# A seven-product FFN with hand-ordered engines: the weight sums in another order, one PSUM copy behind the hidden copies

## The chip, the core and the metric

One core of a Trainium2 chip runs the whole program. The metric is the device time of one execution in microseconds; the kernel before takes 1995.21 us (median of three, 1994.94 to 1995.54). The core has TensorE (PE in the profile; its weight loads are PEld), VectorE (DVE), ScalarE (ACT), GpSimd (POOL) and SyncE (SP), which here only issues DMAs. The engines run their own instruction streams and meet only at semaphores: an instruction counts a semaphore up when it ends, and another engine's stream stops at a wait until the count is reached.

## What is computed

Two layers of a streaming encoder over 640 tokens (512 of a prompt, 8 streams of 16), `D_MODEL` 1024, `D_FF` 2816, all in float32. Each layer is

```
x += 0.5 * SwiGLU_1(RMSNorm(x))
x += Mixer(RMSNorm(x))
x += 0.5 * SwiGLU_2(RMSNorm(x))
def swiglu(h, w_gate, w_up, w_down):
    return (jax.nn.silu(h @ w_gate) * (h @ w_up)) @ w_down
```

so there are four FFNs (ffn0 to ffn3 in the kernel), an attention-and-convolution mixer after ffn0 and a pooling mixer after ffn2. The change touches only the FFNs.

## The kernel before

Float32 precision is made of three fast matmuls: each operand is split into a high part (`fp32r`, a copy on ScalarE) and a low part (operand minus high, a subtraction on VectorE), and `w_hi*v_hi + w_hi*v_lo + w_lo*v_hi` is summed in PSUM (lines 882 to 884).

Each FFN handles its 22 hidden chunks of 128 columns in groups of 4, 6, 6 and 6. The first group is computed plainly. From there on every "step" is a 2x2 block product done with seven products instead of eight (Strassen-Winograd). `STEPS` has 26 steps for an FFN: six hidden chunks of group 1, four output steps of group 1 (an output step is two 128-column tiles of `w_down`), six chunks and four output steps of group 2, and six chunks of group 3, whose output is done plainly. Over the program they are numbered `s`, 26 to an FFN: in ffn1 group 1 has the chunks s = 26 to 31 and the output steps 32 to 35, group 2 the chunks 36 to 41. Groups 1 and 2 are called `SEVEN`; there are eight such groups in the program.

The weights of a step land in `in_raw` as four blocks, `raw[0]`, `raw[1]` (gate tile) and `raw[2]`, `raw[3]` (up tile). GpSimd makes four sums from them (`weight_sum`, line 2376; two instructions for a sum): `raw[2] += raw[3]`, `sums0 = raw[2] - raw[0]`, `sums1 = raw[3] - sums0`, `sums2 = raw[1] - sums0`. `sum_done` counts them. A step's weights are then split in four parts, each one ScalarE copy (`fast_high`, line 1284) and one VectorE subtraction (`fast_low`, line 1736, instruction line 1739): part 1 is `raw[0]`, `raw[1]`; part 2 is `raw[2]` (already summed) and `raw[3]`; part 3 is `sums0`, `sums1`; part 4 is `sums2`. `fast_split` counts the low parts.

TensorE's seven products are called slots 0 to 6, 12 matmuls of 320 columns each in a chunk step. Its order in a step s is: slot 0 of s, slot 3 of s-1, slot 4, slot 1, slot 5 of s-1, slot 2, slot 6. Slot 3 adds onto the PSUM bank in which slot 2 stands, so it first waits until ScalarE has copied slot 2's value out (`in_product`, line 903: `copy_done`). In an output step it waits in the same way for VectorE's `fold` of slot 2 (`fold_product`, `fold_done`). Slots 2 and 3 of a chunk read the `mix_hi` operands, slots 0, 1, 4, 6 read `xg_hi`; slot 3 of an output step reads `ht_hi`.

ScalarE's order in a chunk step is written out in `in_step` (line 1383) and VectorE's in the function of the same name (line 1927). `copy` (line 1355, instruction line 1364) takes slot 0, 2 or 4 out of PSUM. In groups 1 and 2 the hidden values need more work. Where the chunk behind (i-1) is even, VectorE makes a difference in PSUM (line 1888) and ScalarE copies its high part (`upper_split`, instruction line 1368); where it is odd, VectorE makes three hidden sums (line 1898), whose high parts ScalarE copies (`hidden_sum`, instruction line 1373). Below, a step is called even when i-1 is even (i = 1, 3, 5) and odd when i-1 is odd (i = 2, 4). VectorE then adds slot 6 (`gate_high`, instruction line 1859), and slot 4 of the next step waits for that.

SyncE loads a step's two tiles (`load_step`, line 637) once `in_free` says that the buffer of two steps ago is read.

## Time and profile before

| | |
|---|---|
| median of 3 runs | 1995.21 us |
| the profiled execution | 1995.21 us, span 1993.4 us |
| TensorE busy | 1982.4 us (99%) |
| VectorE busy | 1426.7 us (72%) |
| ScalarE busy | 930.7 us (47%) |
| GpSimd busy | 896.7 us (45%) |
| DMA | 165.28 MB, mean 83 GB/s |

The span runs from the first to the last instruction; the execution's time holds 1.8 us more around it. A TensorE instruction's row overlaps its neighbours', since matmuls are pipelined (0.31 us each, one started about every 0.147 us), so a busy share of 99% can hide short waits: they show as a larger distance between two starts.

### The profile page before, as it was taken

Reading aid. Unit: us, or ns where it says so; the run is one execution under the profiler, and the core shown is the slowest. Engines: PE = TensorE matmul, PEld = TensorE weight load, DVE = VectorE, ACT = ScalarE, POOL = GpSimd, SP = SyncE. Lnnn points to the kernel's source line nnn. Section 1 sums busy time; section 2 is a strip of 40 time slices with the busy share of each in tenths; the row PEclk is TensorE's granted clock in tenths of the full one; section 3 lists DMA queues with packets and bytes.
Section 4 is the critical chain, followed back from the end, with each engine's and each line's share of the span. In section 5 each row is a group of like instructions: output and inputs, shape, how many; then the busy total and the mean of one; then the engine's idle time right before and its main releaser. Section 6 shows DMA issues by size and latency. Waiting matters only on the chain.

```text
span 1993.4 us, 35197 instructions
## 1 busy us (share of the span) xinstructions
PE 1982.4 (99%) x13462; PEld 1956.8 (98%) x13462; DVE 1426.7 (72%) x2327; ACT 930.7 (47%) x1642; POOL 896.7 (45%) x979
## 2 busy tenths in 40 slices
PE   9999999999999999999999999999999999999998
PEld 8999999999999999999999999999999999999998
DVE  5778687664866667878767668778767866878665
ACT  6354454543434435445455345454545535455443
POOL 2556666602000055576650336665721355666640
PEclk9999999999999999999999999999999999999999
DMA  6232324323222223232432222323332222232412
GB/s 163 72 85 71 100 70 117 101 62 92 65 64 65 62 66 85 80 91 69 117 101 80 59 64 75 96 80 91 101 108 69 70 58 82 77 99 64 122 38 85
DMA packets 312853, 165.28 MB, mean 83 GB/s; under 512 B 15539, under 2 KB 310271, under 8 KB 312688
## 3 DMA queue, kind: packets, MB, share of 16 engines
q1 hardware_dynamic: 307840, 157.31, 28.4%
q0 software_dynamic: 2672, 4.65, 1.0%
q8 instruction: 109, 1.79, 0.4%
q10 hardware_dynamic: 2176, 1.07, 0.2%
q14 instruction: 56, 0.46, 0.1%
HBM read 159.01 MB, written 4.00 MB: 82 GB/s over the span
## 4 chain that ended last, share of the span: by engine, by line
PE 85%; DVE 7%; issue 2%; DMA 2%; ACT 2%; POOL 1%; SPq 0%; ACTq 0%; DVEq 0%
PE psum L882 16%; PE psum L883 16%; PE psum L884 15%; PE psum L733 12%; PE psum L734 11%; PE psum L735 11%; DVE in_lo L1739 3%; DMA in_raw<-in_ffn_w_up 2%; ACT in_hi L1295 1%; DVE f_lo L1907 1%; DVE psum L1898 1%; POOL sums L2379 1%; PE psum L1182 1%; DVE ht_lo L1903 0%; PE psum L1077 0%
## 5 line engine op out<-in xcount | busy, mean ns | idle before, releaser
L2379 POOL TENSOR_TENSOR sums<-in_raw,sums 128x256 f32<-128x256 f32 (+1 forms) x416 | 433.7, 1071 | 12.1 <-DVE in_lo L1739 3.9
L2379 POOL TENSOR_TENSOR sums<-in_raw 128x256 f32<-128x256 f32 (+1 forms) x208 | 185.1, 910 | 437.3 <-DVE in_lo L1739 385.0
L882 PE MATMUL psum<-xg_hi,in_hi 128*128 128x320 f32 x1152 | 356.8, 310 | 1.8 <-DVE psum L1859 1.8
L883 PE MATMUL psum<-xg_lo,in_hi 128*128 128x320 f32 x1152 | 356.0, 309 | 0.0
L884 PE MATMUL psum<-xg_hi,in_lo 128*128 128x320 f32 x1152 | 355.9, 309 | 0.0
L1739 DVE TENSOR_TENSOR in_lo<-in_raw,in_hi 128x1024 fp32r<-128x1024 f32 (+1 forms) x208 | 274.8, 1322 | 47.5 <-ACT in_hi L1295 47.2
L882 PE MATMUL psum<-mix_hi,in_hi 128*128 128x320 f32 x864 | 267.8, 310 | 0.0
L884 PE MATMUL psum<-mix_hi,in_lo 128*128 128x320 f32 x864 | 267.0, 309 | 0.0
L883 PE MATMUL psum<-mix_lo,in_hi 128*128 128x320 f32 x864 | 267.0, 309 | 0.0
L1295 ACT ACTIVATE in_hi<-in_raw 128x1024 fp32r<-128x1024 f32 (+1 forms) x208 | 205.0, 991 | 116.5 <-PE psum L884 115.1
L733 PE MATMUL psum<-xg_hi,in_hi 128*128 128x320 f32 x800 | 252.3, 315 | 0.9 <-DVE in_lo L1780 0.7
L735 PE MATMUL psum<-xg_hi,in_lo 128*128 128x320 f32 x800 | 247.2, 309 | 0.0
L734 PE MATMUL psum<-xg_lo,in_hi 128*128 128x320 f32 x800 | 247.1, 309 | 0.0
L1295 ACT ACTIVATE in_hi<-sums 128x1024 fp32r<-128x1024 f32 (+1 forms) x208 | 154.9, 790 | 151.3 <-PE psum L884 124.2
L882 PEld LDWEIGHTS psum<-xg_hi,in_hi 128*128 128x128 f32 x1152 | 216.2, 188 | 3.9 <-DVE psum L1859 3.9
L883 PEld LDWEIGHTS psum<-xg_lo,in_hi 128*128 128x128 f32 x1152 | 216.3, 188 | 0.0
L884 PEld LDWEIGHTS psum<-xg_hi,in_lo 128*128 128x128 f32 x1152 | 216.2, 188 | 0.0
L1739 DVE TENSOR_TENSOR in_lo<-sums,in_hi 128x1024 fp32r<-128x1024 f32 (+1 forms) x208 | 190.0, 944 | 30.0 <-ACT in_hi L1295 27.5
L733 PE MATMUL psum<-f_hi,f_out_hi 128*128 128x320 f32 x640 | 198.7, 311 | 0.3
L734 PE MATMUL psum<-f_lo,f_out_hi 128*128 128x320 f32 x640 | 197.7, 309 | 0.0
L735 PE MATMUL psum<-f_hi,f_out_lo 128*128 128x320 f32 x640 | 197.7, 309 | 0.0
L2379 POOL TENSOR_TENSOR in_raw<-in_raw 128x256 f32<-128x256 f32 (+1 forms) x208 | 168.4, 829 | 21.6 <-DMA in_raw<-in_ffn_w_gate 21.6
(267 smaller groups left out, 4502.9 us busy)
## 6 DMA issues: line engine op xcount, KB each, us to landing
in_raw<-in_ffn_w_gate SPq DMA_DIRECT2D x87, 512.0 KB, 5.1
in_raw<-in_ffn_w_up SPq DMA_DIRECT2D x86, 512.0 KB, 4.0
in_raw<-in_ffn_w_down SPq DMA_DIRECT2D x64, 384.0 KB, 4.1
out_raw<-in_ffn_w_down SPq DMA_DIRECT2D x32, 384.0 KB, 3.6
out_raw<-in_ffn_w_down SPq DMA_DIRECT2D x32, 256.0 KB, 2.9
in_raw<-in_mix_w_in SPq DMA_DIRECT2D x14, 512.0 KB, 4.6
out<-y_nat SPq DMA_DIRECT2D x5, 512.0 KB, 3.4
in_raw<-in_mix_w_in SPq DMA_DIRECT2D x8, 256.0 KB, 4.6
```

The lines of the kernel that those rows point to most:

```text
L733: pe.matmul(dst, w_hi, v_hi, start=first, stop=False)
L734: pe.matmul(dst, w_hi, v_lo, start=False, stop=False)
L735: return pe.matmul(dst, w_lo, v_hi, start=False, stop=last)
L882: pe.matmul(dst, w_hi[:, k], v_hi, start=k == 0 and slot in (0, 1, 4), stop=False, skip_group_check=True)
L883: pe.matmul(dst, w_hi[:, k], v_lo, start=False, stop=False, skip_group_check=True)
L884: end = pe.matmul(dst, w_lo[:, k], v_hi, start=False, stop=k == wide - 1, skip_group_check=True)
L1182: last = pe.matmul(dst[:, at:at + matrix.shape[1]], rows, matrix, start=(q == 0), stop=(q == len(parts) - 1), skip_group_check=True)
L1295: act.activation(split_target(in_hi, s, part), split_source(s, part), ACT.Copy).then_inc(fast_hi, 1)
L1739: dve.tensor_tensor(split_target(in_lo, s, part), split_source(s, part), split_target(in_hi, s, part).bitcast(F32), ALU.subtract).then_inc ...
L1898: dve.tensor_tensor(hidden_sum_source(t), a, b, ALU.subtract).then_inc(tsum_done, 1)
L1907: dve.tensor_tensor(f_lo[:, i, cols(half)], src, f_hi[:, i, cols(half)].bitcast(F32), ALU.subtract).then_inc(hidden_lo, 1)
L2379: last = pool.tensor_tensor(to[:, part], a[:, part], b[:, part], op)
```

## The change

Three edits in one. GpSimd makes `sums1` first and straight from the weights (`raw[0] - raw[2]`, the same value), then `raw[2] += raw[3]`, then `sums0`, then `sums2`; a sum that reads or overwrites what its forerunner touched waits for it. So `sum_done` for part 2 is the step's second sum and no longer its first. SyncE waits for all four sums of the buffer's old step before either tile is loaded, and loads the gate tile first. On ScalarE the copy of slot 2 stands behind the copies of the hidden values of an even or odd step.

```diff
@@ in_free
-                eng.wait_ge(sum_done, 4 * s + 4 - tile)
+                eng.wait_ge(sum_done, 4 * s + 4)
@@ load_step
-                for t in (1, 0):
-                    in_free(sp, number, t)
+                in_free(sp, number)
+                for t in range(2):
@@ fast_high
-                    act.wait_ge(sum_done, 4 * s + {2: 1, 3: 3, 4: 4}[part])
+                    act.wait_ge(sum_done, 4 * s + part)
@@ in_step of ScalarE
-                if not last:
-                    copy(s, fast, 2)
                 if even:
                     upper_split(index, g, i - 1)
                 if odd:
                     hidden_sum(index, g, pair, 2)
+                if not last:
+                    copy(s, fast, 2)
@@ block_and_weight_sums
-                    weight_sum(raw[2], raw[2], raw[3], ALU.add, width)
                     if i == 0:
                         pool.wait_ge(block_lo, 7 * index + BLOCKS.index("B21") + 1)
                     if s:
                         pool.wait_ge(fast_split, 4 * (s - 1) + 3)
+                    weight_sum(sums[:, 1], raw[0], raw[2], ALU.subtract, width)
                     pool.wait_ge(sum_done, 4 * s + 1)
+                    weight_sum(raw[2], raw[2], raw[3], ALU.add, width)
+                    pool.wait_ge(sum_done, 4 * s + 2)
                     weight_sum(sums[:, 0], raw[2], raw[0], ALU.subtract, width)
-                    pool.wait_ge(sum_done, 4 * s + 2)
-                    weight_sum(sums[:, 1], raw[3], sums[:, 0], ALU.subtract, width)
+                    pool.wait_ge(sum_done, 4 * s + 3)
```

TensorE's and VectorE's streams are the same in both. ScalarE in an even step of a `SEVEN` group, before: a part 2 copy (`in_hi`), the lower hidden copy (`f_hi`), the copy of slot 2 (`t_51`), the upper hidden copy, then the SiLU of the high gate (line 1349).

```order
L1295 ACTIVATE in_hi<-in_raw 128x1024
L1368 ACTIVATE f_hi<-psum 128x320
L1364 ACTIVATE t_51<-psum 128x320
L1368 ACTIVATE f_hi<-psum 128x320
L1349 ACTIVATE psum<-psum 128x320
```

The same place now:

```order
L1295 ACTIVATE in_hi<-in_raw 128x1024
L1368 ACTIVATE f_hi<-psum 128x320 x2
L1364 ACTIVATE t_51<-psum 128x320
L1349 ACTIVATE psum<-psum 128x320
```

The copy of slot 2 stands behind the upper hidden copy. In an odd step, before:

```order
L1295 ACTIVATE in_hi<-in_raw 128x2x512
L1368 ACTIVATE f_hi<-pair_low 128x320
L1364 ACTIVATE t_51<-psum 128x320
L1373 ACTIVATE ht_hi<-psum 128x320
L1349 ACTIVATE psum<-psum 128x320
```

and now:

```order
L1295 ACTIVATE in_hi<-in_raw 128x2x512
L1368 ACTIVATE f_hi<-pair_low 128x320
L1373 ACTIVATE ht_hi<-psum 128x320
L1364 ACTIVATE t_51<-psum 128x320
L1349 ACTIVATE psum<-psum 128x320
```

Here it stands behind the copy of the third hidden sum (`ht_hi`). GpSimd for one chunk step, before:

```order
L2379 TENSOR_TENSOR in_raw<-in_raw 128x256 [waits in_landed0]
L2379 TENSOR_TENSOR in_raw<-in_raw 128x256
L2379 TENSOR_TENSOR sums<-in_raw 128x256 [waits sum_done,fast_split]
L2379 TENSOR_TENSOR sums<-in_raw 128x256
L2379 TENSOR_TENSOR sums<-in_raw,sums 128x256 [waits sum_done]
L2379 TENSOR_TENSOR sums<-in_raw,sums 128x256
L2379 TENSOR_TENSOR sums<-in_raw,sums 128x256 [waits fast_split]
L2379 TENSOR_TENSOR sums<-in_raw,sums 128x256
```

and now:

```order
L2379 TENSOR_TENSOR sums<-in_raw 128x256 [waits fast_split,in_landed0]
L2379 TENSOR_TENSOR sums<-in_raw 128x256
L2379 TENSOR_TENSOR in_raw<-in_raw 128x256 [waits sum_done]
L2379 TENSOR_TENSOR in_raw<-in_raw 128x256
L2379 TENSOR_TENSOR sums<-in_raw 128x256 [waits sum_done]
L2379 TENSOR_TENSOR sums<-in_raw 128x256
L2379 TENSOR_TENSOR sums<-in_raw,sums 128x256 [waits fast_split,sum_done]
L2379 TENSOR_TENSOR sums<-in_raw,sums 128x256
```

The wait for `fast_split` (the part 3 low split of the step before) stood ahead of the step's second sum and stands ahead of its first now, and the sum that part 2 needs is the second instead of the first.

## Rows read from the trace of the kernel before

**Rows 1.** The page: busy time, share of the span and instructions of each engine.

```profile
PE 1982.4 (99%) x13462; PEld 1956.8 (98%) x13462; DVE 1426.7 (72%) x2327; ACT 930.7 (47%) x1642; POOL 896.7 (45%) x979
```

**Rows 2.** TensorE's waits over the whole program: engine line waited for, total, times, longest.

```profile
PE psum L882 <- DVE psum L1859: 1.8, 8, 0.2
```

**Rows 3.** TensorE's timeline, slot 3 of even step 27: start, length, line, tiles.

```profile
775.56 0.31 PE L882 MATMUL psum<-mix_hi,in_hi 128*128 128x320 f32 x1
```

**Rows 4.** ScalarE's timeline, the same stretch.

```profile
770.62 1.06 ACT L1295 ACTIVATE in_hi<-in_raw 128x1024 fp32r<-128x1024 f32 x1 [0.41 <-PE psum L884]
...
772.24 0.44 ACT L1364 ACTIVATE t<-psum 128x320 f32<-128x320 f32 x1
774.09 0.44 ACT L1368 ACTIVATE f_hi<-psum 128x320 fp32r<-128x320 f32 x1 [1.41 <-DVE psum L1888]
```

**Rows 5.** VectorE's timeline, the same stretch.

```profile
771.71 1.35 DVE L1739 TENSOR_TENSOR in_lo<-in_raw,in_hi 128x1024 fp32r<-128x1024 f32 x1
...
773.56 0.50 DVE L1888 TENSOR_TENSOR psum<-pair_even,psum 128x320 f32<-128x320 f32 x1
```

**Rows 6.** GpSimd's timeline: what follows two sums in a row, step 27 and 28.

```profile
771.93 1.72 POOL L2379 TENSOR_TENSOR sums<-in_raw,sums 128x256 f32<-128x256 f32 x1
...
783.71 0.74 POOL L2379 TENSOR_TENSOR sums<-in_raw,sums 128x256 f32<-128x256 f32 x1
```

**Rows 7.** TensorE's timeline: slot 3 of odd step 28, then slot 4 of 29.

```profile
787.88 0.31 PE L882 MATMUL psum<-mix_hi,in_hi 128*128 128x320 f32 x1
...
790.59 0.31 PE L882 MATMUL psum<-xg_hi,in_hi 128*128 128x320 f32 x1
```

**Rows 8.** ScalarE's timeline, the same stretch.

```profile
783.96 1.05 ACT L1295 ACTIVATE in_hi<-in_raw 128x1024 fp32r<-128x1024 f32 x1
...
786.35 0.42 ACT L1364 ACTIVATE t<-psum 128x320 f32<-128x320 f32 x1
788.60 0.44 ACT L1373 ACTIVATE ht_hi<-psum 128x320 fp32r<-128x320 f32 x1 [1.83 <-DVE psum L1898]
```

**Rows 9.** VectorE's timeline, the same stretch.

```profile
788.09 0.48 DVE L1898 TENSOR_TENSOR psum<-pair_low,psum 128x320 f32<-128x320 f32 x1
...
789.48 0.49 DVE L1859 TENSOR_TENSOR psum<-psum,t 128x320 f32<-128x320 f32 x1
```

**Rows 10.** TensorE's timeline, slot 3 of odd step 30.

```profile
813.02 0.31 PE L882 MATMUL psum<-mix_hi,in_hi 128*128 128x320 f32 x1
```

**Rows 11.** ScalarE's timeline, the same stretch.

```profile
813.60 0.44 ACT L1373 ACTIVATE ht_hi<-psum 128x320 fp32r<-128x320 f32 x1 [1.70 <-DVE psum L1898]
```

**Rows 12.** GpSimd's timeline at two output steps, steps 33 and 35.

```profile
842.41 1.31 POOL L2379 TENSOR_TENSOR sums<-in_raw,sums 128x192 f32<-128x192 f32 x1
...
861.71 1.72 POOL L2379 TENSOR_TENSOR sums<-in_raw,sums 128x256 f32<-128x256 f32 x1
```

**Rows 13.** VectorE's timeline at the same two.

```profile
842.31 0.95 DVE L1739 TENSOR_TENSOR in_lo<-in_raw,in_hi 128x768 fp32r<-128x768 f32 x1
...
861.47 1.36 DVE L1739 TENSOR_TENSOR in_lo<-in_raw,in_hi 128x1024 fp32r<-128x1024 f32 x1
862.75 1.07 DVE L1925 SCALAR_TENSOR_TENSOR x<-psum,x 128x320 f32<-128x320 f32 x2
```

**Rows 14.** TensorE's timeline, slot 3 of s = 33 and of s = 35.

```profile
844.83 0.31 PE L882 MATMUL psum<-ht_hi,in_hi 128*128 128x320 f32 x1
...
863.75 0.31 PE L882 MATMUL psum<-ht_hi,in_hi 128*128 128x320 f32 x1
```

**Rows 15.** ScalarE's timeline in group 3, s = 48.

```profile
1008.65 0.43 ACT L1364 ACTIVATE t<-psum 128x320 f32<-128x320 f32 x1
```

**Rows 16.** TensorE's timeline, slot 3 of s = 48.

```profile
1011.81 0.31 PE L882 MATMUL psum<-mix_hi,in_hi 128*128 128x320 f32 x1
```

**Rows 17.** One stretch of 100 us: busy us (instructions) by engine, granted clock.

```profile
550.00:650.00 100.00, 100.00 (x683) 95.49 (x683) 63.58 (x151) 41.14 (x94) 1.04 (x2) 1.00 0.23 64
```

**Rows 18.** The page: GpSimd's first sum of each step, and what ended its idle time.

```profile
L2379 POOL TENSOR_TENSOR in_raw<-in_raw 128x256 f32<-128x256 f32 (+1 forms) x208 | 168.4, 829 | 21.6 <-DMA in_raw<-in_ffn_w_gate 21.6
```

More of the change, by code:

```diff
@@ L499, in chunk_of, with in_free @@
             return FAST * index + f - PLAIN
-        def in_free(eng, n, tile=0):
+        def in_free(eng, n):
             old = n - 2
```

## The prediction

> **What bounds the kernel.** I read the page first: TensorE is busy 1982.4 us of a span of 1993.4 us [rows 1]. Next the list of TensorE's waits: in the seven-product steps it has one entry, eight waits for `gate_high` on VectorE, 0.2 us at most [rows 2]. So nothing can be won but short gaps, and everything TensorE is made to wait for is added to the time. The questions are therefore how early each thing stands ready that TensorE needs, and which of them the change makes later. For that I read the timelines of the engines around TensorE in ffn1, group 1, and compared them with TensorE's own starts.
>
> The unit: a stretch without gaps has 683 matmuls in 100 us [rows 17], 0.1464 us each, so a product of 12 takes 1.76 us.
>
> The gap behind the eight waits is seen in odd step 28. Its slot 3 starts at 787.88, and slot 4 of the next step would follow at 787.88 + 1.76 = 789.64. Its second triple starts at 790.59, and a triple takes 0.44, so it effectively began at 790.15: 0.51 us lost [rows 7]. VectorE's `gate_high` starts at 789.48 and ends at 789.97 [rows 9]. Eight of these are 4.1 us, 0.2% of the time: all that a better order could win here.
>
> **ScalarE's moved copy, odd steps.** Before, the copy of slot 2 starts at 786.35 and ends at 786.77; it stands 1.1 us ready ahead of slot 3's start at 787.88. Then ScalarE waits until 788.60 for the third hidden sum, which VectorE ends at 788.09 + 0.48 = 788.57 [rows 7 to 9]. Now the copy stands behind this wait. On one engine the next instruction starts some 0.08 us before the row's end of the one ahead (861.47 + 1.36 = 862.83, next 862.75 [rows 13]), so the copy runs from 788.60 + 0.44 - 0.08 = 788.96 to 789.38, and with 0.03 us for the semaphore (788.57 to 788.60) slot 3 starts at 789.41 instead of 787.88: 1.53 us of wait. It ends at 791.17; `gate_high`, which VectorE reaches at 789.48 in any case, is then no longer late, so the 0.51 us goes. Net +1.02. What is queued behind the copy on ScalarE is the SiLU of the high gate at 790.0, which is not moved. In odd step 30 the hidden sum's copy starts at 813.60, slot 3 at 813.02 [rows 10, 11]: 813.60 + 0.44 - 0.08 + 0.42 + 0.03 = 814.41, a wait of 1.39, and no earlier gap to set against it. VectorE's chain to the hidden sum begins when slot 3 of the step before ends, so a delay does not wear off: it recurs.
>
> **GpSimd's order.** The work per step is the same eight instructions. The first sum now waits for the part 3 low split of the step before; the early sum that used to run ahead of that wait goes. So four sums stand in a row behind it, where three stood and then the next step's first: the same occupation, but the sum for part 2 is ready one place later in the row. Part 3 and part 4 are copied over 4 us after their sums in chunk steps, and I count them at nothing. The added own-engine wait costs about 0.07 us of GpSimd, which idles half the time: nothing.
>
> Part 2 in an even step, s = 27 to 28: ScalarE copied it at 770.62. The second sum of the row ends where the next one starts, 771.93 [rows 6], seen on ScalarE at 772.00: 1.38 us later [rows 4]. Behind it are queued VectorE's part 2 low split (771.71), the lower hidden split and the difference (773.56), and behind that ScalarE's upper hidden copy at 774.09 [rows 4, 5]. This chain is without slack, so it moves to 774.09 + 1.38 = 775.47. With the old ScalarE order that would cost nothing, as the copy of slot 2 was at 772.24 and would be at 773.6, ahead of slot 3 at 775.56 [rows 3]. In the new order it comes last: 775.47 + 0.44 - 0.08 + 0.43 + 0.03 = 776.29, a wait of 0.73. ScalarE's move alone would give 774.91, in time. The two edits cost something in even steps only together. Even steps i = 1 and i = 3 do this; i = 5 is the last chunk, whose copies are not moved. In odd steps ScalarE's part 2 copy starts at 783.96 [rows 8], and the instruction behind the second sum in the row at 783.71, so the sum is ready by 783.8 [rows 6]: nothing.
>
> At the output steps slot 3 waits for VectorE's fold of slot 2, which stands behind the part 2 low split. From step 35 into the next group: the sum is ready at 861.71 [rows 12], ScalarE's copy of 1.06 runs from 861.78 to 862.84, the low split of 1.36 from 862.86 to 864.22 instead of 861.47 to 862.83, and half of the 1.07 us of two folds ends it at 864.22 - 0.08 + 0.5 = 864.64 [rows 13], where slot 3 started at 863.75 [rows 14]: a wait of 0.90 us. Between two output steps the tiles are smaller: 842.41 + 0.07 + 0.85 (1.06 x 768/1024, and a fixed part) + 0.02 + 0.95 - 0.08 + 0.5 = 844.72, against slot 3 at 844.83 [rows 12 to 14]: in time by 0.1.
>
> Group 3 has no hidden sums. Its copy of slot 2 at 1008.65 shifts by up to 1.6 us, to an end at 1010.7, and slot 3 starts at 1011.81 [rows 15, 16]: nothing.
>
> **SyncE.** The up tile is asked for one sum later. Its landing is needed by ScalarE's part 1 copy and by GpSimd's first sum, and the latter moves later itself. GpSimd waited for landings 21.6 us in all [rows 18]; these waits become cover. Cost from 0 to nothing that I can see; I take 0.
>
> **The sum.** For one of the eight groups: 0.73 (i = 1) + 1.02 (i = 2) + 0.73 (i = 3) + 1.39 (i = 4) + 0.90 (into the next group) = 4.77 us. Eight groups: 38.2 us. The profiled execution took 1995.21 us, span 1993.4 and 1.8 around it, and is the median of the runs, so the time is 1995.2 + 38.2 = 2033.4 us.
>
> Bounds. VectorE's part 2 low split takes 1.35 us where it begins as a GpSimd instruction ends, and a GpSimd instruction alone 0.83 [rows 5, 18]; now the split starts inside the third sum. If it has to sit out half of an instruction more, 0.4 us, at the two even places, the group change and the two 0.1 us margins (0.3 late each there), a group costs 4.77 + 1.2 + 0.6 = 6.6 and the time is 2048. If on the other hand the row of sums runs faster, because VectorE stands idle while it waits, the second sum is ready by up to 1 us sooner (its second half takes 1.72 against a mean of 0.83), and even steps and group change cost nothing: the first rival.
>
> A page speaks of this place. The Trainium skill, SBUF — State Buffer (SBUF: two separate sides), says that VectorE with two SBUF inputs and GpSimd exclude each other for a whole instruction. GpSimd's 1.72 beside VectorE's 1.35 [rows 5, 6] fits it. By it the shifted split loses the rest of the GpSimd instruction it runs into, which leans to the upper bound, 2048 instead of 2033.
>
> **Rivals.**
> Only ScalarE's move bites, in the odd steps: 8 x (1.02 + 1.39) = 19.3, so 2014.5 us. For it: 0.73 and 0.90 rest on a sum that might come sooner. Against: the rows of GpSimd that stay are in the same place beside the same VectorE work.
>
> Faster: the gap before slot 4 goes and the new waits don't appear, 8 x 0.51 = 4.1 us, 1991.1 us. That asks the third hidden sum in odd steps to come 1.5 us sooner than at 788.60, so that the copy ends by 787.88. VectorE's chain to it would have to lose its stretching by GpSimd, but GpSimd's sums lie beside it as before. From 0.5 us of that on, it is still slower.
>
> No difference: copy or sum are not needed where I read it, 1995.2 us. Against: line 903 has the wait for the copy as a plain count, and TensorE's stream is the same.
>
> The clock: 16 waits of some 1.5 us make the granted clock fall to the lower level. Priced at one product at half speed for each, 16 x 1.76 = 28 more: 2061 us. Rows 17 show 1.00, the 2.4 GHz level, in a stretch of the mixer where the weight loads are at 95% and short gaps lie between matmuls, so I hold it unlikely. The Trainium skill, TensorE: Matmul & The Clock Gate (Part 1: The HAM clock gate), says that an idle TensorE drops to half; whether it applies at waits this short no row here shows.
>
> **Chances.** The forecast with its bounds 0.80, only the odd steps 0.12, faster 0.03, no difference 0.03, clock 0.02. The range is 2019 to 2048: it leaves out the rivals, 0.2 together, and reaches up to the forecast's upper bound; its low end is where one of the two smaller terms fails in full and the others come out smaller. What this measurement can tell from no change is 0.2%, 4 us: slower by more 0.95, within it 0.03, faster 0.02, since the faster rival lies just at that bound.
>
> **What would show it.** In the profile after: TensorE's list of waits has ScalarE's line 1364 as a new entry with about 32 waits, half of them near 1.5 us and half near 0.7; a second entry for VectorE's line 1925 with 8 waits of about 0.9; the eight for line 1859 are gone. ScalarE's copy (1364) in an odd step directly follows line 1373. GpSimd's busy time stays at 897 us within 15, and DMA wins or loses nothing. If waits on 1364 exist only in odd steps, the sum's readiness was misread; if none exist, the forecast is wrong altogether. Waits for DMA in TensorE's or GpSimd's list would mean that SyncE's edit was priced wrongly.

## The result and the profile after

The changed kernel takes 2046.05 us (median of four runs, 2044.79 to 2048.06) against 1995.32 us for the kernel before in the same session: a ratio of 1.0255, 95% interval 1.0238 to 1.0273. The profiled execution took 2044.41 us, span 2042.5. The forecast was 2033.4 in a range of 2019 to 2048: slower it is, inside the range, but 12.7 us above the number. The page of the kernel after, busy time by engine, then the weight copies of ScalarE and the low splits of VectorE (busy, mean ns | idle before, what ended it):

```profile
PE 1993.6 (98%) x13462; PEld 1957.1 (96%) x13462; DVE 1431.2 (70%) x2327; ACT 927.1 (45%) x1642; POOL 889.3 (44%) x979
...
L1739 DVE TENSOR_TENSOR in_lo<-in_raw,in_hi 128x1024 fp32r<-128x1024 f32 (+1 forms) x208 | 275.7, 1328 | 137.5 <-ACT in_hi L1295 137.5
...
L1295 ACT ACTIVATE in_hi<-in_raw 128x1024 fp32r<-128x1024 f32 (+1 forms) x208 | 204.9, 991 | 223.8 <-POOL in_raw L2379 117.2
```

Against [rows 1] the instruction counts are the same. ScalarE and GpSimd are busy 3.6 and 7.4 us less, VectorE 4.5 us more, and TensorE's matmuls 11.2 us more. On TensorE that is no added work: rows of matmuls overlap, and at each wait they come apart by 0.16 us and the first one behind it is 0.10 longer (both shown below); 40 waits of 0.26 us are 10.4. The weight loads went from 1956.8 to 1957.1 us only. The Trainium skill, Perfetto Trace Analysis (Identifying the Most-Contended Engine), calls the busy share of the weight loads the better measure of TensorE and that of the matmuls a bad one; this trace agrees: the matmuls still show 98% of a span that holds 49 us more of waits, and the weight loads' share fell from 98% to 96%. The second and third line show what the new GpSimd order does to the rest: part 2's sum (`in_raw`) now ends 117 us of ScalarE's idle time, and VectorE's low split waits 137.5 us for ScalarE's copy, where it was 47.2 before.

TensorE's waits in the kernel after: line waited for, total, times, longest.

```profile
PE psum L882 <- ACT t L1364: 33.6, 32, 1.4
PE psum L882 <- DVE x L1925: 7.1, 8, 0.9
```

This is the pattern forecast: 32 waits for ScalarE's copy, 8 for the fold, and the entry of [rows 2] is gone. But the sum, 40.7 us, is less than the 49.2 us by which the profiled time grew. The list of the weight loads closes the gap. The same view for the weight loads, kernel after:

```profile
PEld psum L882 <- ACT t L1364: 42.0, 32, 1.7
PEld psum L882 <- DVE x L1925: 12.8, 24, 1.2
...
PEld psum L882 <- DVE pair_low L1882: 1.8, 12, 0.2
```

and kernel before:

```profile
PEld psum L882 <- DVE psum L1859: 3.9, 8, 0.5
...
PEld psum L882 <- DVE f_lo L1907: 2.5, 8, 0.3
PEld psum L882 <- DVE pair_odd L1865: 1.7, 8, 0.2
```

After, 42.0 + 12.8 + 1.8 = 56.6; before, 3.9 + 2.5 + 1.7 = 8.1. The difference is 48.5 of 49.2 us. It also shows 24 waits for the fold where the matmuls' list has 8.

To place the rest I took the end of each of the 728 products of the seven-product steps in both traces and looked where the distance from one to the next grew. Per group, with the same value in all eight groups within 0.05 us for the large entries:

| place | forecast | measured |
|---|---|---|
| slot 3, even step i = 1 | 0.73 | 0.96 |
| slot 3, odd step i = 2 | 1.53 | 1.67 |
| slot 4 after it (old gap gone) | -0.51 | -0.50 |
| slot 3, even step i = 3 | 0.73 | 0.95 |
| slot 3, odd step i = 4 | 1.39 | 1.67 |
| slot 3 of the last output step | 0.90 | 1.15 |
| slot 3 of the second and third output step | 0 | 0.22 each |
| slot 0 of i = 3 and i = 5 | 0 | 0.16 each |
| slot 5 of i = 5, slot 1 of the first output step | 0 | -0.22, -0.31 |
| sum, and for eight groups | 4.77, 38.2 | 6.15, 49.2 |

TensorE in the kernel after at slot 3 of even step 27, the product of [rows 3]: first the weight loads, then the matmuls (start, length, tiles, idle time before it in brackets).

```profile
787.20 0.19 PEld L884 LDWEIGHTS psum<-xg_hi,in_lo 128*128 128x128 f32 x1
788.35 0.19 PEld L882 LDWEIGHTS psum<-mix_hi,in_hi 128*128 128x128 f32 x1 [0.96 <-ACT t L1364]
...
788.35 0.41 PE L882 MATMUL psum<-mix_hi,in_hi 128*128 128x320 f32 x1 [0.70 <-ACT t L1364]
788.60 0.31 PE L883 MATMUL psum<-mix_lo,in_hi 128*128 128x320 f32 x1
```

And the weight load of slot 3 of step 28 before, whose matmul starts at 787.88 [rows 7]:

```profile
787.73 0.19 PEld L882 LDWEIGHTS psum<-mix_hi,in_hi 128*128 128x128 f32 x1
```

In the stream a weight load starts 0.15 us ahead of its own matmul. The program waits ahead of the product, so the load is held too. After a wait as long as this one both rows start together, and the next matmul follows 0.25 us later instead of 0.15. So a restart costs 0.10 us beyond the lateness of the matmul, and TensorE's own bracket (0.70) understates the loss (0.96) while that of the weight load (0.96) gives it exactly. The Trainium skill, TensorE: Matmul & The Clock Gate (Architectural detail: the array is 16× 32×32, not 1× 128×128), says that TensorE pulls a weight load ahead of matmuls in flight; the 0.15 us agree with it.

The chain that leads there, kernel after, on GpSimd, ScalarE and VectorE:

```profile
781.48 2.42 POOL L2379 TENSOR_TENSOR in_raw<-in_raw 128x256 f32<-128x256 f32 x2
783.98 1.44 POOL L2379 TENSOR_TENSOR sums<-in_raw 128x256 f32<-128x256 f32 x2
...
784.02 1.06 ACT L1295 ACTIVATE in_hi<-in_raw 128x1024 fp32r<-128x1024 f32 x1 [1.89 <-POOL in_raw L2379]
...
785.11 1.39 DVE L1739 TENSOR_TENSOR in_lo<-in_raw,in_hi 128x1024 fp32r<-128x1024 f32 x1 [1.40 <-ACT in_hi L1295]
...
787.00 0.50 DVE L1888 TENSOR_TENSOR psum<-pair_even,psum 128x320 f32<-128x320 f32 x1
...
787.53 0.44 ACT L1368 ACTIVATE f_hi<-psum 128x320 fp32r<-128x320 f32 x1 [2.13 <-DVE psum L1888]
787.87 0.43 ACT L1364 ACTIVATE t<-psum 128x320 f32<-128x320 f32 x1
```

Part 2's sum ends at 783.90, the part 2 copy starts 0.12 us later, and low split, difference and upper hidden copy follow one behind the other. The copy of slot 2 ends at 788.30, where slot 3's matmul was due at 787.50 (a weight load that starts at 787.20, and two more distances of 0.15).

In odd step 28, kernel after:

```profile
801.16 0.48 DVE L1898 TENSOR_TENSOR psum<-pair_low,psum 128x320 f32<-128x320 f32 x1
...
801.67 0.44 ACT L1373 ACTIVATE ht_hi<-psum 128x320 fp32r<-128x320 f32 x1 [2.16 <-DVE psum L1898]
802.01 0.43 ACT L1364 ACTIVATE t<-psum 128x320 f32<-128x320 f32 x1
...
802.49 0.19 PEld L882 LDWEIGHTS psum<-mix_hi,in_hi 128*128 128x128 f32 x1 [1.67 <-ACT t L1364]
```

The copy follows line 1373 directly and ends at 802.44; the slot was due at 800.93.

The clock, a stretch of 100 us of the kernel after (columns as in [rows 17]) with the waits of steps 27 to 30 in it:

```profile
780.00:880.00 100.00, 95.80 (x643) 93.96 (x642) 74.54 (x118) 45.65 (x78) 61.52 (x70) 1.00 0.27 75
```

Granted clock 1.00, the 2.4 GHz level, with TensorE idle up to 1.67 us at a time in its weight loads.

### The profile page after: what moved, and what is told of

It reads as the page before. It is cut to its first block, busy times and chain, and to the rows that moved or that the text cites. A ratio compares the mean times of both kernels' runs of the same rounds, so it can differ in the third digit from the quotient of the medians.

```text
span 2042.5 us, 35204 instructions
## 1 busy us (share of the span) xinstructions
PE 1993.6 (98%) x13462; PEld 1957.1 (96%) x13462; DVE 1431.2 (70%) x2327; ACT 927.1 (45%) x1642; POOL 889.3 (44%) x979
## 4 chain that ended last, share of the span: by engine, by line
PE 75%; DVE 11%; POOL 5%; ACT 4%; issue 3%; DMA 0%; ACTq 0%; SPq 0%; POOLq 0%; DVEq 0%
PE psum L882 13%; PE psum L883 12%; PE psum L884 12%; PE psum L733 12%; PE psum L735 11%; PE psum L734 11%; DVE in_lo L1739 6%; ACT in_hi L1295 3%; POOL in_raw L2379 3%; POOL sums L2379 2%; DVE f_lo L1907 1%; DVE psum L1898 1%; ACT t L1364 1%; PE psum L1182 1%; DVE ht_lo L1903 1%
## 5 line engine op out<-in xcount | busy, mean ns | idle before, releaser
L2379 POOL TENSOR_TENSOR sums<-in_raw 128x256 f32<-128x256 f32 (+1 forms) x416 | 343.4, 845 | 517.6 <-DVE in_lo L1739 446.8
L1739 DVE TENSOR_TENSOR in_lo<-in_raw,in_hi 128x1024 fp32r<-128x1024 f32 (+1 forms) x208 | 275.7, 1328 | 137.5 <-ACT in_hi L1295 137.5
L2379 POOL TENSOR_TENSOR sums<-in_raw,sums 128x256 f32<-128x256 f32 (+1 forms) x208 | 219.6, 1075 | 8.1
L2379 POOL TENSOR_TENSOR in_raw<-in_raw 128x256 f32<-128x256 f32 (+1 forms) x208 | 212.9, 1044 | 8.1
L882 PEld LDWEIGHTS psum<-mix_hi,in_hi 128*128 128x128 f32 x864 | 162.2, 188 | 42.0 <-ACT t L1364 42.0
```

Of the source, the lines that this page charges most:

```text
L882: pe.matmul(dst, w_hi[:, k], v_hi, start=k == 0 and slot in (0, 1, 4), stop=False, skip_group_check=True)
L1739: dve.tensor_tensor(split_target(in_lo, s, part), split_source(s, part), split_target(in_hi, s, part).bitcast(F32), ALU.subtract).then_inc ...
L2379: last = pool.tensor_tensor(to[:, part], a[:, part], b[:, part], op)
```

## The experiments

Theory A of the expectations is the prediction's mechanism with the sizes that the trace after gave: the moved copy waits behind the hidden copies, the shifted part 2 sum does the rest, and a held weight load costs what it is late. The times, against 1995.3 for the kernel before (1995.3 to 1995.4 in each session):

| kernel | us | ratio, 95% interval |
|---|---|---|
| changed kernel | 2046.05 | 1.0255 (1.0238 to 1.0273) |
| ScalarE's move alone | 2013.21 | 1.0088 (1.0074 to 1.0102) |
| GpSimd's order alone | 2012.68 | 1.0086 (1.0072 to 1.0100) |
| SyncE's edit alone | 1994.95 | 0.9997 (0.9988 to 1.0006) |
| copy late in even steps only | 2026.71 | 1.0160 (1.0143 to 1.0177) |
| copy late in odd steps only | 2030.84 | 1.0178 (1.0163 to 1.0193) |
| move alone, an extra short copy in odd steps | 2017.11 | 1.0109 (1.0094 to 1.0124) |
| move alone, two short copies in even steps | 2014.68 | 1.0095 (1.0080 to 1.0110) |
| move alone, three short copies in even steps | 2015.07 | 1.0096 (1.0081 to 1.0112) |
| GpSimd's order, fold first | 1999.74 | 1.0021 (1.0011 to 1.0030) |
| before, `gate_high` first | 1988.25 | 0.9964 (0.9950 to 0.9977) |
| GpSimd's order, fold first, `gate_high` first | 1991.41 | 0.9979 (0.9970 to 0.9989) |

### ScalarE's move alone

```diff
                 if even:
                     upper_split(index, g, i - 1)
                 if odd:
                     hidden_sum(index, g, pair, 2)
+                if not last:
+                    copy(s, fast, 2)
```

(the same two lines gone from ahead of it; GpSimd and SyncE as before)

> The kernel before with ScalarE's move alone (copy of slot 2 behind the hidden copies); GpSimd's and SyncE's order as before. Theory A (a late copy of slot 2 costs in odd steps by itself, in even steps only together with GpSimd's order; each wait costs some 0.15 us more than the copy is late, as TensorE restarts): TensorE's list has 16 waits on line 1364, the two kinds of odd step lose 1.68 and 1.67 us and win back the 0.51 us gap, 8 x 2.85 = 22.8, less a few us for small gaps that close: 2014 to 2019 us. Rival B (the even steps' waits come from ScalarE's move alone): 32 waits, 8 x (2.85 + 1.92) = 38: 2033 us. Rival C (no cost of a restart; what the changed kernel took beyond the forecast is VectorE and GpSimd in each other's way, which this kernel doesn't have): 8 x 2.41 = 19.3 and no wait longer than the copy is late: 2014.5 us, which only the products' own delays can tell from A.

Measured: 2013.21 us (2013.07 to 2013.49). TensorE's waits:

```profile
PE psum L882 <- ACT t L1364: 21.0, 16, 1.4
```

Sixteen waits, all in odd steps: +1.64 at i = 2 and +1.51 at i = 4, with the old gap of 0.5 before slot 4 gone. In even steps the copy is in time, as the forecast had it. The time itself lies 0.8 us under theory A's range and close to rival C's 2014.5, so it does not tell the two apart: small gains of 0.2 us each at slot 5 and slot 1 offset the longer waits. The waits do: they are longer than the copy is late (at i = 2 in step 28 1.64 where the copy ends 1.49 after the matmul's due time), which C excludes, and there are 16 of them, which excludes B.

### GpSimd's order alone

```diff
-                    weight_sum(raw[2], raw[2], raw[3], ALU.add, width)
                     if s:
                         pool.wait_ge(fast_split, 4 * (s - 1) + 3)
+                    weight_sum(sums[:, 1], raw[0], raw[2], ALU.subtract, width)
+                    weight_sum(raw[2], raw[2], raw[3], ALU.add, width)
                     weight_sum(sums[:, 0], raw[2], raw[0], ALU.subtract, width)
```

(cut; its other waits, the old line for `sums1`, which goes, and ScalarE's count for part 2 are as in the change)

> The kernel before with the order of GpSimd's sums alone, and ScalarE's waits that follow from it; ScalarE's order and SyncE's as before. Theory A: no wait on line 1364; 8 waits on VectorE's fold (line 1925) into the next group of 1.15 us, and 0.21 us at each of two output steps: 8 x 1.57 = 12.6, the 0.51 us gap behind gate_high stays: 2007 to 2009 us. Rival B (the sums' order is behind even steps too, whatever ScalarE does): 8 x 1.92 more, 2023 us. Rival D (the order costs nothing by itself): 1995 us.

Measured: 2012.68 us (2011.83 to 2014.00), some 4 us over the expectation. TensorE's waits:

```profile
PE psum L882 <- DVE x L1925: 7.1, 8, 0.9
PE psum L882 <- DVE psum L1859: 2.0, 8, 0.3
PE psum L882 <- DVE pair_low L1882: 1.4, 8, 0.2
```

No wait on line 1364: the later sum does nothing to even steps while the copy keeps its old place. The fold's eight waits cost 1.15 each and the other output steps 0.22. The third line the prediction did not have: slot 0 of i = 3 and i = 5 waits for the hidden values' lower half (`hidden_low`, line 1882, which VectorE does behind its weight splits), +0.26 and +0.44 a group, 5.6 us in all. Three smaller delays add 1.6 us, and slot 5 of i = 5 and slot 1 of the first output step give back 3.0; together these are the 4 us over. In the changed kernel slot 0 waits 0.16 each, probably because TensorE is later there anyway; that was not tested by itself.

Together the two edits alone give 17.9 + 17.4 = 35.3 us of the 50.7. The remaining 15.4 are the even steps in the main, 8 x (0.96 + 0.95) = 15.3; the other differences (slot 0 waits 3.1 us less, i = 4 waits 1.3 more, and the gains at slot 5 count once) nearly cancel. Neither edit alone makes an even step wait for the copy, so the statement that these cost something only together holds.

### SyncE's edit alone

```diff
-                for t in (1, 0):
-                    in_free(sp, number, t)
+                in_free(sp, number)
+                for t in range(2):
```

(and `in_free` waits for all four sums, as in the change)

> The kernel before with SyncE's edit alone: both tiles asked for after the fourth sum, the gate tile first. Theory A: nothing, 1995.3 within 1 us; GpSimd's waits for landings grow by some us. Rival E (the later up tile reaches GpSimd's first sum, and through it part 2): above 1998 us.

Measured: 1994.95 us (1994.61 to 1996.56), no difference, and TensorE's list of waits is that of the kernel before.

### The copy late in even steps only, and in odd steps only

Both from the changed kernel. Even only (odd only has the two conditions exchanged):

```diff
+                if not last and not even:
+                    copy(s, fast, 2)
                 if even:
                     upper_split(index, g, i - 1)
+                    if not last:
+                        copy(s, fast, 2)
                 if odd:
                     hidden_sum(index, g, pair, 2)
-                if not last:
-                    copy(s, fast, 2)
```

> The changed kernel, but the copy of slot 2 stands late in even steps only; in odd steps it is back ahead of the hidden sum's copy. Theory A (even steps need both edits): 16 waits on line 1364 of 0.7 us, each 0.96 us lost, on top of the 17 us that the sums' order cost alone: 17 + 8 x 1.92 = 32, 2024 to 2028 us. Rival B (the even waits come from the odd ones: VectorE pushed late by the odd steps): no waits on 1364, 2012 us.

Measured: 2026.71 us (2026.37 to 2028.87); +0.96 at i = 1 and +1.24 at i = 3, 16 waits on line 1364.

> The changed kernel, but the copy of slot 2 stands late in odd steps only. Theory A: 16 waits on line 1364 of 1.4 us; 1.68 + 1.67 - 0.51 in a group beside the sums' order's own 1.15 + 0.42 and less 0.4 for small gaps that close, 8 x 4.2 = 34, 2027 to 2031 us. With e5 it makes up the changed kernel. Rival B: the even waits are there too, 2044 us.

Measured: 2030.84 us (2030.57 to 2031.22); +1.67 at i = 2 and at i = 4, 16 waits.

Both fit theory A in place and number of the waits, not in every size (it had 0.96 for both even steps), and the parts add: 2026.71 + 2030.84 - 2012.68 (what both share) = 2044.9 against 2046.05. They also place two odd values of the table above. Slot 3 of i = 4 is late by 1.67 with GpSimd's order, whether even steps wait or not, and by 1.51 without it; so 0.16 of it belong to GpSimd's order. The rows show it: the hidden values' low split ahead of that hidden sum (line 1907) takes 0.88 us in the kernel with ScalarE's move alone, and 1.03 with GpSimd's order, as the GpSimd instruction that it meets has 0.67 us left instead of 0.54 (more on this below). And an even step after an odd one that waited waits less (0.95 against 1.24).

### A longer and a shorter cover for the copy

First an extra copy of 192 columns ahead of the late copy in odd steps, from the kernel with the move alone, into PSUM columns that nothing reads:

```diff
+                if slot == 2 and fast % 6 in (2, 4) and fast % 18 < 12:
+                    act.activation(psum[:, 0, HALF:512], psum[:, chain_bank(s, slot), 0:512 - HALF], ACT.Copy)
                 act.activation(second_copy if slot == 4 else first_copy, ...)
```

> The kernel with ScalarE's move alone, and in the 16 odd steps one more short ScalarE copy (192 columns of PSUM, into columns that nothing reads) ahead of the copy of slot 2. Theory A (TensorE starts slot 3 when this copy is done, whatever else): each of the 16 waits grows by the short copy's time less the overlap, about 0.25 us, and nothing else moves: 2013.2 + 4 = 2017 us. Rival G (slot 3 waits for something of VectorE's that comes at the same time): 2013 us.

Measured: 2017.11 us (2016.89 to 2017.44); slot 3 of i = 2 +1.89 instead of +1.64 and of i = 4 +1.76 instead of +1.51. ScalarE's rows in an odd step show what was added:

```profile
794.07 0.44 ACT L1375 ACTIVATE ht_hi<-psum 128x320 fp32r<-128x320 f32 x1 [2.17 <-DVE psum L1900]
794.40 0.33 ACT L1365 ACTIVATE psum<-psum 128x192 f32<-128x192 f32 x1
794.65 0.43 ACT L1366 ACTIVATE t<-psum 128x320 f32<-128x320 f32 x1
```

The extra copy moves the next one by 0.25 us (its row is 0.33 long, but the next starts 0.08 before its end), and TensorE loses 0.25 at each of 16 places: once the copy is the last thing that TensorE waits for, each 0.1 us on ScalarE is 0.1 us of the program. Rival G, that slot 3 really waits for something of VectorE's, would have left 2013 us.

Then the other side: how late may it be before TensorE loses anything? From the kernel with the move alone, short copies ahead of slot 2's copy in the even steps i = 1 and 3, where there was room. Two of 192 columns, and in the second kernel, whose edit this is, 184, 192 and 8:

```diff
+                if slot == 2 and fast % 6 in (1, 3) and fast % 18 < 12:
+                    for bank, low, high in ((0, 320, 504), (1, 320, 512), (0, 504, 512)):
+                        act.activation(psum[:, bank, low:high], psum[:, chain_bank(s, slot), 0:high - low], ACT.Copy)
                 act.activation(second_copy if slot == 4 else first_copy, ...)
```

> The kernel with only ScalarE's copy moved, and in the first and fourth even steps' place (steps i=1 and i=3 of the groups) two extra copies of 192 columns ahead of slot 2's copy; their results are not used. By the rows of the kernel with the move alone the copy now ends some 0.5 us before slot 3's weight load would start (0.33 us an extra copy, end 779.11 moved to about 779.6 or 779.8, weight load 779.68, matmul 779.82). Theory A (the copy is due when the weight load starts): if the copy ends before 779.68, no cost, 2013.2. Theory C (the copy is due when the matmul starts): 2013.2 also. This kernel is the reference for the next one.

> As the kernel with two short copies, and a third of 8 columns behind them, so that slot 2's copy ends between the start of slot 3's weight load and the start of its matmul as they stood. Theory A (due at the weight load): 16 further waits on L1364 in the steps i=1 and i=3, each costing 0.1 to 0.35 us, 2 to 5 us over the kernel with two short copies. Theory C (due at the matmul, the weight load may wait at no cost): no more than 0.5 us over it.

Measured: 2014.68 us (2014.36 to 2014.88) and 2015.07 us (2014.23 to 2015.77), 1.5 and 1.9 over the move alone. Of the 16 places two waited with two copies and one with three, 0.6 to 0.7 us each, at i = 3 of ffn0's first group in both kernels and at step 27 in the one with two copies. They repeat in no other group. In all three VectorE's part 2 low split took 1.77 or 1.78 us, as it met a GpSimd instruction 0.70 us before that one's end (more on this below), where it took 1.35 at i = 3 in the kernel with the move alone and 1.37 at step 27 in the kernel with three copies; at step 27 the upper hidden copy behind it started at 780.31 instead of 779.27. Between the two kernels there is no difference that these runs can tell, which is what theory C had forecast. But the kernel did not put the question as it was meant to: in 15 of its 16 places the load was held by 0.04 us at most, and none of the 0.1 to 0.35 us that theory A had priced came about. The rows of even step 27 in the kernel with three copies show the case with the most delay, 0.03 us. ScalarE's last copy, the weight loads and the matmuls:

```profile
780.11 0.45 ACT L1367 ACTIVATE t<-psum 128x320 f32<-128x320 f32 x1
...
780.43 0.19 PEld L884 LDWEIGHTS psum<-xg_hi,in_lo 128*128 128x128 f32 x1
780.61 0.19 PEld L882 LDWEIGHTS psum<-mix_hi,in_hi 128*128 128x128 f32 x1
...
780.57 0.31 PE L884 MATMUL psum<-xg_hi,in_lo 128*128 128x320 f32 x1
780.72 0.32 PE L882 MATMUL psum<-mix_hi,in_hi 128*128 128x320 f32 x1
```

The copy ends at 780.56, the held load starts at 780.61 where 780.58 was due, and its matmul starts at 780.72, 0.15 after the one before it: on time. A load that starts 0.11 before its matmul's due time is early enough.

What lies between 0.04 and 0.15 is seen in the kernel before, at slot 0 of the second output step (33), first two weight loads and then two matmuls:

```profile
833.93 0.19 PEld L884 LDWEIGHTS psum<-f_hi,in_lo 128*128 128x128 f32 x1
834.17 0.19 PEld L882 LDWEIGHTS psum<-f_hi,in_hi 128*128 128x128 f32 x1
...
834.22 0.37 PE L882 MATMUL psum<-f_hi,in_hi 128*128 128x320 f32 x1
834.42 0.30 PE L883 MATMUL psum<-f_lo,in_hi 128*128 128x320 f32 x1
```

The load is some 0.10 late (834.17 against 834.08). Its matmul is on time at 834.22, 0.15 behind the one before, but its row is 0.37 long and the next follows after 0.20: 0.06 lost. So theory C, that the load may wait at no cost until the matmul is due, is wrong, and theory A holds but for the first 0.04 us: the loss is what the load is late, less 0.04. Two waits of the changed kernel fit: 788.35 against 787.35 due is 1.00 late and cost 0.96, 802.49 against 800.78 due is 1.71 late and cost 1.67. With 0.05 us from the copy's end to the load, the copy is due 0.16 us before slot 3's matmul.

### Two moves on VectorE

The fold of slot 2 ahead of the part 2 low split in the output steps, on top of GpSimd's order:

```diff
+                    fold(index, g, q, 2)
                     fast_low(s + q + 1, 2)
-                    fold(index, g, q, 2)
```

> The kernel with GpSimd's order alone, and on VectorE, at the output steps 1 to 3, the fold of slot 2 ahead of the next step's part 2 low split instead of behind it. Theory A (slot 3 waited for the fold, the fold for the low split, that for ScalarE's copy of part 2, that for the second sum): the eight waits of 0.9 us on line 1925 and the two small ones of a group go, 2012.7 - 8 x 1.57 = 2000.1 us, what remains being the slot 0 waits on line 1882 and the old gap. Rival H (the low split, now 0.4 us later still, is what comes next and takes its place at slot 4): 2006 us or more.

Measured: 1999.74 us (1999.22 to 2001.28). TensorE's waits:

```profile
PE psum L882 <- DVE psum L1859: 2.0, 8, 0.3
PE psum L882 <- DVE pair_low L1882: 1.4, 8, 0.2
```

The fold's waits are gone, and with them 12.9 us, of 8 x (1.15 + 0.22 + 0.22) = 12.7, so rival H (2006 us or more) falls. What the shifted sum costs at output steps is the fold behind the low split and nothing else.

And on the kernel before, `gate_high` ahead of the low part of the third hidden sum in the odd steps:

```diff
                 if odd:
+                    gate_high(s, fast)
                     hidden_sum_low(index, g, pair, 2)
```

(and no second time at the start of the next step)

> The kernel before with one edit on VectorE alone, none of the change's: in odd steps of the seven-product groups gate_high stands ahead of the low split of the third hidden sum instead of behind it, so it runs while VectorE waits for ScalarE. Theory A: it ends about 788.98 instead of 789.97, the 0.51 us gap ahead of slot 4 goes in all eight groups and nothing takes its place: 1995.3 - 4.1 = 1991.2 us. Rival F (the gap was not gate_high, or the low split that is 0.4 us later costs as much at the hidden sums' product): 1994 to 1996 us.

Measured: 1988.25 us (1988.07 to 1990.28), 0.36% below the kernel before. This is the fastest of all the versions. VectorE in step 28, then TensorE at the turn from slot 3 to slot 4:

```profile
788.37 0.48 DVE L1898 TENSOR_TENSOR psum<-pair_low,psum 128x320 f32<-128x320 f32 x1
788.76 0.49 DVE L1859 TENSOR_TENSOR psum<-psum,t 128x320 f32<-128x320 f32 x1
...
789.48 0.31 PE L882 MATMUL psum<-mix_hi,in_hi 128*128 128x320 f32 x1
789.92 0.31 PE L882 MATMUL psum<-xg_hi,in_hi 128*128 128x320 f32 x1
```

`gate_high` starts straight behind the sum, where before 0.9 us lay between the two, a stand for ScalarE's `ht_hi` and the low part [rows 9], and slot 4 follows slot 3's last triple by 0.44: no gap. Besides the 0.50 a group it brings 0.22 at slot 5 of i = 5 and 0.18 at slot 1 of the first output step, which neither theory had; 8 x 0.90 = 7.2 against the 7.1 measured. The weight loads' list had shown both places before (1.7 us for line 1865 at slot 5, 2.5 us for line 1907 at slot 1), the matmuls' list neither.

All three together, GpSimd's new order with both moves:

> The kernel before with the GpSimd order of the change and two moves on VectorE that answer it: the fold of slot 2 ahead of the part 2 low split at the output steps, and gate_high ahead of the third hidden sum's low split in the odd steps. Theory A (each price belongs to one named wait, and they add): the fold-first kernel's 1999.7 less the 7 us that gate_high first gave alone is 1992.7; the waits on L1925 and L1859 are both gone, and what stays over gate_high first alone (1988.3) is the wait of slot 0 for the third hidden sum's low part, 0.70 us per group. Theory B (gate_high first delays that low part further, by its own 0.33 us, so the slot 0 waits grow): 1995 to 1998.

Measured: 1991.41 us (1990.63 to 1992.50). The weight loads' waits in the seven-product steps:

```profile
PEld psum L882 <- DVE pair_low L1882: 3.9, 16, 0.3
```

Theory A, that the prices add (1992.7), holds to 1.3 us; theory B, that the waits of slot 0 would grow, does not: they are 0.25 at i = 3 and fell from 0.44 to 0.25 at i = 5, which is the 1.3 us. What is left over the best kernel, 3.2 us, is these 3.9, less 1.0 at slot 1 of the first output step and with 0.4 at the first slot of the groups. So even with these two answers to it, GpSimd's order gains nothing here.

## Why the prediction was right, and where it was off

**The order of things** was read rightly. Where the waits come (32, 8), which line ends them, that the even steps need both edits, that the gap before slot 4 closes, that SyncE's edit and group 3 cost nothing: each stands in the profile after. The experiments show all but the last by themselves; group 3's products keep their distances in every trace.

**The failed step is the size of each wait**, the term that was taken from "copy ends" to "slot 3 starts" with 0.03 us between. For step 28 the copy's end was forecast 1.50 us after the matmul's due time, and it is 1.51 (802.44 against 800.93). To that come 0.05 us for the semaphore and 0.10 for the restart, because the wait holds the weight load: 1.67, not 1.53. The same 0.12 sits in each of the five waits, 8 x 5 x 0.12 = 4.8 us of the 11.0 missing. The row that would have told it, the weight load 0.15 ahead of its matmul, was in the trace of before.

**Part 2's sum** was taken to be ready where the third sum's first half started before. It came 0.08 us later against slot 3, and the chain in the even steps 0.10 (copy end 0.80 after the due time instead of 0.70); the fold into the next group came 0.09 later (881.63 against a due 880.65, forecast 0.89). Three such terms: 8 x 0.29 = 2.3 us. The odd step i = 4 was 0.16 later by GpSimd's order: 1.3 us.

**"In time by 0.1" at the output steps** was no margin. The prediction gave it a price in its upper bound, 0.3 us a place, but none in its sum. Kernel after, step 33, VectorE and then the held weight load:

```profile
859.89 1.05 DVE L1739 TENSOR_TENSOR in_lo<-in_raw,in_hi 128x768 fp32r<-128x768 f32 x1 [1.05 <-ACT in_hi L1295]
860.87 1.47 DVE L1925 SCALAR_TENSOR_TENSOR x<-psum,x 128x320 f32<-128x320 f32 x3
...
861.40 0.19 PEld L882 LDWEIGHTS psum<-ht_hi,in_hi 128*128 128x128 f32 x1 [0.21 <-DVE x L1925]
```

The low split took 1.05 instead of the 0.95 of [rows 13] (it met a GpSimd instruction 0.24 us before that one's end, see below), the first of the three folds ends near 861.35, and the load was due at 861.15. 0.22 lost at two output steps, 3.5 us. Here the deadline of the matmul instead of the load and the 0.1 of the split together turned the sign of the margin.

**Not in the sum at all**: the waits of slot 0 (+2.6 us) and the small gains at slots 5 and 1 (-4.3 us). The prediction listed what slot 3 waits for and took the other slots to be as they were; that these two terms nearly cancel was luck. 4.8 + 2.3 + 1.3 + 3.5 + 2.6 - 4.3 = 10.2 of the 11.0.

**The upper bound** of 2048 lay near the result by luck: its reason did not come about. It let VectorE's low split lose 0.4 us more to a GpSimd instruction, and it took the old 1.35 us for a split that begins as a GpSimd instruction ends [rows 5]. That reading was wrong. Before, a low split with no GpSimd instruction beside it, and the GpSimd row into which the split of 771.71 fell:

```profile
748.75 1.21 DVE L1739 TENSOR_TENSOR in_lo<-in_raw,in_hi 128x1024 fp32r<-128x1024 f32 x1
...
770.25 1.72 POOL L2379 TENSOR_TENSOR sums<-in_raw,sums 128x256 f32<-128x256 f32 x1
```

After, the split ahead of part 2's sum, the second half of that sum, and the GpSimd row into which the moved split of 785.11 fell:

```profile
781.80 1.50 DVE L1739 TENSOR_TENSOR in_lo<-in_raw,in_hi 128x1024 fp32r<-128x1024 f32 x1 [0.66 <-ACT in_hi L1295]
...
782.18 1.72 POOL L2379 TENSOR_TENSOR in_raw<-in_raw 128x256 f32<-128x256 f32 x1
784.68 0.74 POOL L2379 TENSOR_TENSOR sums<-in_raw 128x256 f32<-128x256 f32 x1
```

The split of 771.71 started 0.26 us before a GpSimd row's end (771.97) and took 1.35; that of 785.11 started 0.31 before one (785.42) and took 1.39; alone it takes 1.21. All 258 such splits of the two traces that began at least 0.18 us before a GpSimd row's end took, within 0.01 us, 1.22 plus what was left of that row less 0.14. The other way round, a GpSimd instruction of 256 columns that starts inside such a split ends 0.6 us after it (781.80 + 1.50 = 783.30, and 783.90), against 0.74 by itself. So whichever starts second sits the other out. This is the rule of the Trainium skill, SBUF — State Buffer (SBUF: two separate sides), for VectorE with two SBUF inputs and GpSimd, and the trace agrees with it. The prediction's use of it missed the size: the old split had already sat out such a rest, and the moved one sat out 0.05 us more. It also shows why part 2's sum did not come sooner, as the first rival asked: its second half, 1.72 us long, is held by the split of part 1, and ends 0.60 behind it as the same row did before (769.87 + 1.50 = 771.37, and 771.97).

**The rivals.** Only odd steps: the kernel with ScalarE's move alone shows what that would have been, 2013.2 (forecast 2014.5). No difference: the 32 waits, and the kernel with the extra copy in odd steps, show that the copy is needed where line 903 waits for it. Faster: it needed the hidden sum 1.5 us sooner, and its copy still came at 1.5 late. The clock: 32 waits up to 1.67 us, granted clock 1.00; the kernel with the extra copies waited up to 1.9 us in its weight loads, with the same clock.

## What to carry to other kernels

On an engine that is busy to the end, find the due time of each thing it waits for at its first held instruction, for TensorE the weight load and not the matmul, and sum the waits in the weight loads' list; the matmuls' list left out 0.26 us of each wait here, and the short ones altogether. A margin of 0.1 us between two readings is none: give it a price and a chance in the sum. When an early, short instruction that releases another engine stands behind one that must wait for a third engine, as the copy did after the change and `gate_high` did before it, put the short one first, and the same goes for the fold behind the low split: the copy alone cost 18 us that way, the fold 13, and `gate_high` won 7. And where VectorE and GpSimd work side by side, a row's length says little until one has seen which of the other's rows it met, and how much of it was left.

## What the runs showed of the hardware

- A TensorE product whose weight load is held by more than 0.15 us restarts with load and matmul rows starting together, the first matmul row 0.41 us long and the second matmul 0.25 us behind, against 0.15 in the stream. Held by some 0.10, the load lets its matmul start on time, and the second follows after 0.20. In both the loss is what the load is late, less 0.04.
- A VectorE low split (128x1024, two SBUF inputs) takes 1.21 us alone, and started 0.26, 0.31 or 0.70 us before a GpSimd row's end 1.35, 1.39 and 1.77; a GpSimd instruction of 128x256 takes 0.74 alone and ends 0.6 us after a split that it started in.
- 0.05 us lie between the end of the releasing row and the start of the held load (802.44 to 802.49, 788.30 to 788.35).
- Idle stretches of 0.7 to 1.9 us, 16 to 32 of them in the program, leave the granted clock at 1.00.
- A ScalarE copy of 192 columns out of PSUM moves what follows by 0.25 us, one of 320 columns by 0.34 (787.53 to 787.87); an 8-column copy takes a row of 0.16 us and moves what follows by 0.06 (780.05 to 780.11, step 27 of the kernel with three short copies).
